# Sample attention with a scan over rows, weights turned after they are finished, and values summed over pages in PSUM

**Profiler page.** How to read it: one execution, slowest core, us unless ns; L and a number is a source line. 1 busy time by engine, 2 the same in 40 slices (tenths; PEclk the granted TensorE clock), 3 DMA queues, 4 the chain that set the end, 5 groups by cost and what they waited for, 6 DMA issues and landing times.

```text
span 1086.9 us, 20219 instructions
## 1 busy us (share of the span) xinstructions
PE 1033.2 (95%) x7960; PEld 950.8 (87%) x7960; DVE 593.6 (55%) x821; ACT 431.5 (40%) x654; POOL 230.4 (21%) x196
## 2 busy tenths in 40 slices
PE   6999989999999999999999999999968999899996
PEld 6889979999999999999888888888846766689996
DVE  6544454444334446665658887788773333256634
ACT  5111144443123333332256657766672322223411
POOL 2000042221022222525522222230001000014231
PEclk8999989999999999999999999999976899889998
DMA  9322212223222233322122222322145777603202
GB/s 258 98 78 78 77 40 77 77 77 107 83 86 80 80 90 89 94 79 78 58 78 59 83 73 81 90 60 77 39 175 214 257 271 276 214 21 98 59 1 83
DMA packets 148268, 111.28 MB, mean 102 GB/s; under 512 B 3971, under 2 KB 138259, under 8 KB 148115
## 3 DMA queue, kind: packets, MB, share of 16 engines
q1 hardware_dynamic: 148210, 110.49, 33.0%
HBM read 103.53 MB, written 6.95 MB: 102 GB/s over the span
## 4 chain that ended last, share of the span: by engine, by line
PE 90%; DVE 5%; ACT 2%; issue 1%; DMA 1%; POOL 0%; DVEq 0%; SPq 0%; ACTq 0%; POOLq 0%
PE acc L1154 65%; PE acc L1457 2%; PE ob_pair L1381 2%; PE ob_pair L1310 2%; PE zb_pair L1515 2%; PE zb_pair L1279 1%; PE ob_pair L1471 1%; PE acc L1367 1%; PE acc L1356 1%; PE zb_pair L1356 1%; PE zb_pair L1506 1%; PE zb_pair L1367 1%; PE zb_pair L1480 1%; PE zb_pair L1491 1%; DVE vt L1713 1%
## 5 line engine op out<-in xcount | busy, mean ns | idle before, releaser
L1154 PE MATMUL acc<-act_hi,w_hi 128*128 128x272 f32 x1904 | 404.1, 294 | 8.6 <-DVE act_lo L1634 4.2
L1154 PE MATMUL acc<-act_hi,w_lo 128*128 128x272 f32 x1904 | 394.8, 289 | 0.0
L1154 PE MATMUL acc<-act_lo,w_hi 128*128 128x272 f32 x1904 | 394.5, 289 | 0.0
L1154 PEld LDWEIGHTS acc<-act_hi,w_hi 128*128 128x128 f32 x1904 | 299.7, 189 | 14.1 <-issue 9.1
L1154 PEld LDWEIGHTS acc<-act_lo,w_hi 128*128 128x128 f32 x1904 | 300.8, 189 | 0.0
L1154 PEld LDWEIGHTS acc<-act_hi,w_lo 128*128 128x128 f32 x1904 | 299.0, 190 | 0.0
L832 ACT ACTIVATE w_hi<-raw 128x1024 fp32r<-128x1024 f32 x120 | 125.2, 1048 | 149.0 <-PE acc L1154 144.0
L1605 DVE TENSOR_TENSOR w_lo<-raw,w_hi 128x1024 fp32r<-128x1024 f32 x120 | 155.9, 1300 | 15.7 <-ACT w_hi L832 14.3
L678 POOL TENSOR_TENSOR raw<-raw,cols 128x1024 f32<-128x1024 f32 x32 | 67.8, 2121 | 155.7 <-DMA raw<-in_w_kv_dram 83.1
L1883 DVE TENSOR_TENSOR_SCAN absz<-relz,absz 128x128 f32<-128x128 f32 (+3 forms) x64 | 65.2, 1060 | 1.6 <-ACT absz L999 1.6
L740 POOL TENSOR_TENSOR u_r<-u_r,s_t 128x544 f32<-128x544 f32 x16 | 36.2, 2266 | 134.6 <-DVE s_t L1808 134.6
(11 more groups left out here) (249 smaller groups left out, 1260.9 us busy)
## 6 DMA issues: line engine op xcount, KB each, us to landing
raw<-in_w_in_a_dram SPq DMA_DIRECT2D x48, 512.0 KB, 4.1
kpage<-in_cache_k_dram SPq DMA_DIRECT2D x32, 512.0 KB, 5.9
vpage<-in_cache_v_dram SPq DMA_DIRECT2D x32, 512.0 KB, 5.4
raw<-in_w_out_a_dram SPq DMA_DIRECT2D x16, 512.0 KB, 3.9
raw<-in_w_ple_gate_dram SPq DMA_DIRECT2D x16, 512.0 KB, 3.8
raw<-in_w_kv_dram SPq DMA_DIRECT2D x16, 512.0 KB, 3.8
raw<-in_w_in_b_dram SPq DMA_DIRECT2D x16, 512.0 KB, 3.9
raw<-in_w_out_b_dram SPq DMA_DIRECT2D x8, 512.0 KB, 5.4
```

What stands on the lines that cost most here:

```text
L1154: mm = pe.matmul(t[:, c, 0:TH], wt[:, s, kt, :], xt[:, kt, c * TH:(c + 1) * TH], start=start and kt == kts[0] and wt is w_hi and xt is xh, ...
```

**Starting point.**

| quantity | value |
|---|---|
| time, median of 3 runs | 1089.46 us (1089.18 to 1092.33) |
| profiled execution: its time, its span | 1088.64 us, 1086.9 us |
| TensorE matmul busy (PE) | 1033.2 us, 95% |
| VectorE, ScalarE, GpSimd busy | 593.6, 431.5, 230.4 us |
| chain that ended last | PE 90%, DVE 5%, ACT 2% |
| step of sequence 0 begins (`after_s`) | 847.45 us |
| last page loads issued (values of sequence 7) | 930.4 us |
| sample output read for the output product (DVE, L2080) | 955.18 us |
| ScalarE writes `v_out` (L906), at 144.2 us | 2.092 us |
| TensorE idle for `vhat` (L1279), near 145 us | 4.4 us |

**Computes.**

```python
def stick_breaking(q, k, v, bias, q_pos, k_pos):          # per block of queries
    z = einsum('bqhd,bkhd->bhqk', q, k) * scale + bias
    mask = k_pos[None, :] < q_pos[:, None]
    log_1mb = where(mask, log_sigmoid(-z), 0.0)
    after = cumsum(log_1mb, axis=3, reverse=True) - log_1mb   # over the later keys
    w = where(mask, exp(log_sigmoid(z) + after), 0.0)
    return einsum('bhqk,bkhd->bqhd', w, v)

# sample group: past_k = cache_k[page_table], past_v = cache_v[page_table],
# 4 pages of [128 tokens, 16 heads, 64] in float32 for each of 8 sequences; then the new keys and values
v = layer_norm(v, ln_g, ln_b)                              # layer 0; chunk_v_sample is v of the sample rows
```

**Modification.** The weights of a cached key are now made with the queries on the partitions: ScalarE and VectorE take the two parts of the softplus from the logits, VectorE sums them from the last key to the first with one scan, and ScalarE takes the exponential, with the sum over the new keys in its bias (`bias_new`). The finished weights are turned (`turn_weights_s`), and the products with the 4 pages add up in one PSUM bank (`values_s`); the output is turned by two transposes. The order of the steps changes on every engine, and so does the order of the page loads in the queue: the sets stay two. The keys of sequence 1 are turned earlier, ahead of the sums over the new keys. In layer 0 `v_out` is written after the first `normalise`, and GpSimd's work on it is cut into four parts between its first products; GpSimd scales two weight panels (`EARLY`) before its last squares of layer 0. The two first turns of the mix are written out of their loop for that.

The diff, cut: of the removed lines only the order of loads and steps is kept, the others stand in the functions above.

```diff
+            def next_keys(b):
+                sp.wait_ge(keyed, (max(c for c in range(b) if SET[c] == SET[b]) + 1) * KEYS)
+                load_keys(b)
+            def next_values(b):
+                sp.wait_ge(v_full, max(c for c in range(b) if SET[c] == SET[b]) + 1)
+                load_values(b)
...
             load_keys(1)
             load_values(1)
-            for b in range(2, NB + 1):
-                if b < NB:
-                    sp.wait_ge(keyed, (b - 1) * KEYS)
-                    load_keys(b)
-                if b > 2:
-                    sp.wait_ge(v_full, (b - 2) * 2)
-                    load_values(b - 1)
+            next_keys(2)
+            for b in range(2, NB):
+                next_values(b)
+                if b + 1 < NB:
+                    next_keys(b + 1)
...
+            def sample_row(c):
+                cs = slice(c * (E_A // 4), (c + 1) * (E_A // 4))
+                if c == 0:
+                    pool.wait_ge(vout_step, 1)
+                pool.tensor_tensor(v_out[:, cs], v_out[:, cs], lng_bc[:, cs], ALU.mult).then_inc(vout_step, 1)
+                pool.wait_ge(vout_step, c + 2)
+                pool.tensor_tensor(v_out[:, cs], v_out[:, cs], lnb_bc[:, cs], ALU.add).then_inc(vout_done, 1)
...
+                if layer == 0:
+                    for _ in range(EARLY):
+                        scale_next()
                 squares(KT - 1, True)
...
-            nc.scalar.activation(v_out[:, :], v_nat[0:NS, QB, :], ACT.Identity, bias=ln_s[0:NS, 3, QB:QB + 1],
...
+                if first:
+                    nc.scalar.activation(v_out[:, :], v_nat[0:NS, QB, :], ACT.Identity, bias=ln_s[0:NS, 3, QB:QB + 1],
+                                         scale=ln_s[0:NS, 2, QB:QB + 1]).then_inc(vout_step, 1)
...
             def logs_b(b):
+                act.wait_ge(zrow_full, b + 1)
+                nc.scalar.activation(absz_b[:, :], ob[0][:, :], ACT.Abs, bias=bias_row[:, 0:1]).then_inc(abs_done_s, 1)
+                act.wait_ge(abs_done_s, b + 1)
+                nc.scalar.activation(absz_b[:, :], absz_b[:, :], ACT.Exp, scale=-1.0).then_inc(act_step, 1)
+                ah.step()
+                act.wait_ge(act_step, ah.now())
+                nc.scalar.activation(absz_b[:, :], absz_b[:, :], ACT.Ln, bias=1.0).then_inc(logs_done, 1)
+            def weights_b(b):
+                act.wait_ge(left_s, b + 1)
+                if b == 0:
+                    act.wait_ge(biased, 1)
+                else:
+                    act.wait_ge(w_turned_s, b)
+                nc.scalar.activation(wr_b[:, :], relz_b[:, :], ACT.Exp, bias=bias_new[:, b:b + 1])\
+                    .then_inc(exps_done, 1)
+            def rows_b(b):
+                act.wait_ge(v_full, b + 1)
+                if b > 0:
+                    act.wait_ge(os_full, b + 1)
+                nc.scalar.activation(o_row[:, :], ob[1][:, 0:PAGES * DH], ACT.Copy).then_inc(v_read, 1)
             def step_s(b):
+                if b + 1 < NB:
+                    logs_b(b + 1)
                 if b + 2 < NB:
                     keys_out(b + 2, 0)
-                if b > 0:
+                rows_b(b)
                 if b + 1 < NB:
+                    weights_b(b + 1)
                 if b + 2 < NB:
                     keys_out(b + 2, 2)
...
             act.wait_ge(xs_done, 1)
             nc.scalar.activation(as_n[:, :, :], xs_n[:, :, :], ACT.Abs).then_inc(act_step, 1)
             logs_s(as_n[:, :, :])
+            act.wait_ge(bias_in, 16 * PAGES)
+            logs_b(0)
+            keys_out(1, 0)
             act.wait_ge(ds_done, 1)
             nc.scalar.activation(ws_n[:, :, :], xs_n[:, :, :], ACT.Exp).then_inc(exps_done, 1)
             keys_out(1, 2)
+            weights_b(0)
...
+            def turn_weights_s(b):
+                pe.wait_ge(exps_done, b + 2)
                 for g in range(PAGES):
+                    mm = pe.transpose(zb[0][:, g * P:(g + 1) * P], wr_b[:, g * P:(g + 1) * P], ident[:, :])
+                mm.then_inc(w_turned_s, 1)
+            def values_s(b):
+                pe.wait_ge(wts_done_s, b + 1)
+                pe.wait_ge(v_in[SET[b]], (TURN[b] + 1) * (16 * PAGES))
+                if b > 0:
+                    pe.wait_ge(v_read, b)
+                else:
+                    pe.wait_ge(os_read, 1)
                 for g in range(PAGES):
+                    for j in range(PAGES):
+                        mm = pe.matmul(ob[1][j * QZ:(j + 1) * QZ, 0:PAGES * DH], wts_b[:, g, j * QZ:(j + 1) * QZ],
+                                       vpage[SET[b]][g][:, j * PAGES * DH:(j + 1) * PAGES * DH], start=g == 0,
+                                       stop=g == PAGES - 1, skip_group_check=True)
                 mm.then_inc(v_full, 1)
             def turn_outputs(b):
+                pe.wait_ge(v_read, b + 1)
+                if b > 0:
+                    pe.wait_ge(os_read, b + 1)
+                for k in range(2):
+                    mm = pe.transpose(zb[1][:, k * P:(k + 1) * P], o_row[:, k * P:(k + 1) * P], ident[:, :])
                 mm.then_inc(os_full, 1)
             def step_s(b):
-                after_s(b)
+                turn_weights_s(b)
                 if b + 1 < NB:
                     logits_s(b + 1)
-                if b > 0:
-                    turn_outputs(b - 1)
-                pe.wait_ge(os_read, b + 1)
-                values_s(b, 0)
-                for two in range(2):
-                    if b + 2 < NB:
-                        keys(b + 2, two)
-                values_s(b, 1)
-                if b + 1 < NB:
-                    turn_logits(b + 1)
-                for two in range(2, KEYS):
-                    if b + 2 < NB:
-                        keys(b + 2, two)
+                if b + 2 < NB:
+                    keys(b + 2, 0)
+                    keys(b + 2, 1)
+                values_s(b)
+                if b + 2 < NB:
+                    keys(b + 2, 2)
+                    keys(b + 2, 3)
+                turn_outputs(b)
...
             logits_s(0)
+            keys(1, 0)
+            keys(1, 1)
             pe.wait_ge(softs_done, 1)
             pe.matmul(zb[0][0:NS, :], negtri[0:NS, 0:NS], sp_n[:, :, :], start=False, stop=True,
                       skip_group_check=True).then_inc(afters_done, 1)
+            pe.wait_ge(rows_set, PAGES)
+            for b in range(NB):
+                mm = pe.matmul(zb[1][:, b:b + 1], sp_rows[:, b, :], ones[0:NS, 0:1], start=True, stop=True,
+                               skip_group_check=True)
+            mm.then_inc(sums_full, 1)
+            keys(1, 2)
+            keys(1, 3)
+            pe.wait_ge(turn_read, 2 * NP + 4)
             pe.wait_ge(exps_done, 1)
             for hp in range(NP):
                 mm = pe.matmul(ob[1][:, hp * 2 * NS:(hp + 1) * 2 * NS], vs_nat[:, hp * P:(hp + 1) * P],
                                ws_n[:, 2 * hp:2 * hp + 2, :], start=hp == 0, stop=hp == NP - 1,
                                skip_group_check=True)
             mm.then_inc(os_full, 1)
             for b in range(NB):
                 step_s(b)
...
-                if b > 0:
+            def scan_b(b):
+                dve.wait_ge(rel_done_s, b + 1)
                 dve.wait_ge(logs_done, b + 2)
+                dve.tensor_tensor_scan(absz_b[:, ::-1], relz_b[:, ::-1], absz_b[:, ::-1], 0.0, ALU.add, ALU.add)\
+                    .then_inc(scanned_s, 1)
+                dve.wait_ge(scanned_s, b + 1)
+                dve.tensor_tensor(relz_b[:, :], ob[0][:, :], absz_b[:, :], ALU.subtract).then_inc(left_s, 1)
+            def relu_b(b):
+                dve.wait_ge(abs_done_s, b + 1)
+                dve.wait_ge(exps_done, b + 1)
+                dve.tensor_scalar(relz_b[:, :], ob[0][:, :], bias_row[:, 0:1], 0.0, ALU.add, ALU.max)\
+                    .then_inc(rel_done_s, 1)
+            def weights_out(b):
+                dve.wait_ge(w_turned_s, b + 1)
+                dve.tensor_copy(wts_b[:, :, :].rearrange("p g n -> p (g n)"), zb[0][:, :]).then_inc(wts_done_s, 1)
             def outputs(b):
                 dve.wait_ge(os_full, b + 2)
                 for e in range(2):
                     r = slice(e * DH, (e + 1) * DH)
+                    per = P + 2 * NQ
+                    ov = zb[1][r, 0:2 * per].rearrange("p (k x) -> p k x", x=per)[:, :, e * NQ:e * NQ + P]
+                    ov = ov.rearrange("p k (j y) -> p j k y", y=QZ)[:, :, :, 0:NQ]
+                    at_b = slice(b * NQ, (b + 1) * NQ)
+                    split = lambda x: x[r, :, at_b].rearrange("p (j k) q -> p j k q", k=2)
+                    ins = dve.tensor_tensor(split(os_s), ov, split(on_s), ALU.add)
                 ins.then_inc(os_read, 1)
             def step_s(b):
-                if b > 0:
+                weights_out(b)
                 if b + 1 < NB:
+                    relu_b(b + 1)
                 if b + 2 < NB:
                     keys_out(b + 2, 1)
                 if b + 1 < NB:
+                    scan_b(b + 1)
```

(167 more changed lines are left out.)

35 lines of the change are left out of this document (removed).

**After the run.** Change in run time: +1.1%.

| | before | changed |
|---|---|---|
| time, median | 1089.32 us (1085.08 to 1092.33, 4 runs) | 1101.62 us (1098.08 to 1102.33, 4 runs) |
| ratio, 95% interval | | 1.0109 (1.0069 to 1.015) |
| profiled execution: time, span | 1088.64, 1086.9 us | 1098.08, 1096.3 us |
| PE matmul busy | 1033.2 us, 95% | 991.5 us, 90% |
| keys of sequence 1 issued | 826.11 us | 819.73 us |

The change is slower by 1.1%, and the whole interval lies above 1. The profiled execution of the changed kernel is the fastest of its four: between the two profiled executions the time grew by 9.4 us, between the medians by 12.3. TensorE lost 41.7 us of work and the program still got longer, so the work was not what set the end. One line of the page's groups says where the time went: the turns of the key pages (L1520) now wait for the load of those pages.

A forecast was written before the change was run, and what follows sets the result against it. A queue-order loop was to bound the sample stage at 19.8 us per sequence: 851 us, five loops of 99 and about 16 give 966 against 955; with about 2 us regained in layer 0, net 8.5 slower: 1098 us, range 1081 to 1110.

The forecast's parts named there:

- closed loop: Sample stage: value loads wait for products, key loads queue behind values, next products wait for key turns; period taken as 19.8 us.
- The landing: Sample-stage page loads: both sets, values and keys, have landed 13.0 us after the issue.
- The key turns: TensorE in the sample stage: two turns of key pages before the next products, 1.9 to 3.3 us.
- The clock: TensorE's granted clock in the sample stage: period 17.5 us at full clock, 20.6 at half; 19.8 taken.
- TensorE alone: Sample stage after the change: TensorE's own work would need some 8.5 us per sequence.
- The sum: Sample stage: first products' end, five loops and last two sequences give 966 us against 955, 11 us lost.
- the first products end: Sample stage: first products end near 851 us, estimated from the shorter chain before step 0.
- five loops: Sample stage: five periods of the queue-order loop give 99 us.
- The last two sequences: End of the sample stage: the last two sequences, whose pages are already loaded, take about 16 us.
- the stated term: Layer 0: moving `v_out` behind the first normalise gives back about 2 us of ScalarE's 2.09 us.
- The stated way to the other side: Sample stage: TensorE keeps its clock, loads land in 11 us; period 15.5 us, stage end near 943, time 1076 us.

**Why the prediction was right, and which of its terms were off.**

The prediction was 1098 us, slower, because of a closed loop in the sample stage: loads of page values wait for products, loads of keys wait behind them in the queue, and the next products wait for those keys. The changed kernel took 1101.62 us against 1089.32, and the loop is there.

**The main cause, shown.** The change made TensorE's part of a step shorter and put the loads of the next keys behind the loads of values in the one queue that issues both. The values must wait until the products of two sequences earlier have freed their buffer, so the keys wait for that too, although their own buffer has long been free (in the loop read above since 870.14 us, with the issue at 893.75). The next products stand behind the first turns of just those keys. Loads and products therefore alternate, at 20.66 us for each sequence instead of the 14.3 us of the kernel before. With the keys issued ahead of the values, and nothing else changed, the changed kernel took 1045.12 us: that order costs it about 56.5 us, and the rest of the change, layer 0 with it, is worth 43 us against 1088.41 for the kernel before on that chip. (The 1101.62 us were measured in another round, where the kernel before took 1089.32 us.) With the new order alone put into the kernel before, it took 1121.25 us, at 20.55 us for each sequence.

**The terms of the loop.** The prediction took 0.8 us to the issue, 13.0 us until both sets have landed, key turns of 1.9 to 3.3 us, and products of 1.85 us at full clock or about 3.5 at half; from these it chose 19.8 us. The loop from 869.02 to 889.33 us measured 13.95 us until the keys had landed, 3.67 us for the key turns, 1.91 us for the products and 0.74 us to the next issue. The landing was put 1 us too low: the estimate came from the kernel before, which issued the same loads in the same order and had them landed after 13.0 us; why they took longer here is not shown. The key turns lie above the range, and the products at its lower end. The clock was the open point: TensorE idled for 9.6 us ahead of the key turns and not for about 6; it was granted 0.50 (1.2 GHz) at the end of that idle stretch and through the key turns, and was back at or near 1.00 (2.4 GHz) for the products. The estimate that TensorE alone would need some 8.5 us for a sequence held: with the keys issued first it was busy 34.1 of 40 us, which is 8.6 us for each period of 10.15.

**The sum.** Counted from the issue of the keys of sequence 1, the stage lasts until 955.18 us in the kernel before (129.07 us) and until 966.80 us in the changed one (147.07 us): 18.0 us lost, where the prediction had 11. Two terms of the sum were too small: the first products end 27.3 us after that issue (at 847.05 us), not 24.9, and five loops take 103.3 us, not 99. The last two sequences took 16.5 us as against 16. These are one execution each: in the run with TensorE's order of layer 0 put back, the same stage took 153.8 us (822.16 to 975.95 us, with the first instruction behind it as the end; 147.5 in the changed kernel by that count).

**Layer 0: the stated term was nearly right, and a larger one was left out.** The prediction gave 2 us for writing `v_out` on ScalarE behind the first `normalise`, which makes `vhat`, the rows that TensorE's first spatial product waits for. The stretch of layer 0 in question is 6.7 us shorter. With TensorE's order in the first turn of the mix put back, and `v_out` left in its new place, TensorE's wait for `vhat` was 2.2 us, where it is 4.4 us in the kernel before, and the stretch was 2.7 us shorter: that is the stated term. The other 4.0 us are the one left out: the new order lets TensorE run two panel products, 12.27 us, before it needs `vhat`, and so the wait disappears whole. The prediction read ScalarE's instruction and overlooked the reorder on TensorE. At the start of the sample loads the changed kernel was 6.4 us ahead; two more executions of the same program up to there (the runs with the order of loads or of products changed) came to 816.14 and 816.24 us, so that this lead varies from 6.4 to 10 us.

**What was luck.** The errors cancel in part: 6.4 us won ahead of the stage, 18.0 lost in it, 2.2 won behind it (from ScalarE's copy of the sample output to the end 129.04 us against 131.26; its cause is open) make the 9.4 us by which the profiled span grew. The prediction's 8.5 us came from 2 and 11, which make 9. The side and the mechanism were right; that the size came so near was luck, since the stage lost 7.0 us more than forecast and the rest won 6.6 us more. By the medians the kernel lost 12.3 us.

**The stated way to the other side** was loads that land in 11 us with TensorE at full clock, a period of 15.5 us and 1076 us in all (its own terms put the end of the stage at 944.5 us, not at the 943 it gave). Neither condition held: landing took 13.95 us, and the key turns ran at 0.50.

**What to carry to other kernels.**

A queue that issues loads in program order passes every wait on to the loads behind it. For each load, note what the queue waits for ahead of it and which work needs it, and follow that round until it meets itself; a closed round costs its whole latency in each turn, however short the work has become. Where engines and DMA are busy in turns and each near one half, look for such a round before shortening any work.

**What the runs showed of the hardware that was not expected.**

- The same loads reached very different rates. In the loop of the changed kernel the 3 us windows rise to 416 GB/s and fall to nothing, 201 GB/s over the period; with the keys issued first, 396 to 409 GB/s held for 40 us at a DMA share of 1.00 to 1.03. The Trainium skill (DMA: Bandwidth & Descriptors, Bandwidth) gives 341 GB/s for one load of 1 MB and 425 GB/s for 16 MB on one core, issued from GpSimd, and 435 GB/s as the ceiling of the fabric. The trace agrees with that ceiling: loads of 512 KB issued one behind the other by SP held up to 409 GB/s, 94% of it.
- Issuing a pair takes long here: four loads through the page table need 3.6 us of the queue, and from the first value load to the last key load of a pair (869.02 to 876.7 us) pass 7.7 of the 13.95 us until the landing. The Trainium skill (DMA: Bandwidth & Descriptors, Issuing engines are not separate DMA queues) calls the time to initiate a DMA usually small relative to the DMA itself. For one issue the trace agrees, 0.34 us against 6.24 us to the landing of the last key load; what adds up is eight loads in a row at 1.1 us each, most of it the reading of the page number (L587) and small steps around it.
- The granted clock fell to 0.50 in each idle stretch of the loop and stayed there through most or all of the first key turns, which took 3.67 us where the kernel before turned as many at the full clock in 1.90 us. So an idle TensorE was paid for twice: in the wait, and in the work next behind it. The Trainium skill (TensorE: Matmul & The Clock Gate, What's actually happening) knows two levels, 1.2 and 2.4 GHz; 0.50 and 1.00 in the windows are these two, and values between them are windows that hold both.
